# Two-layer streaming encoder on eight cores: the sample's work and the second layer's weight loads are moved around the layer boundary

### Which function is being tuned?

```
even_mixer (layer 0):  proj = rmsnorm(x) @ w_in          # u, q, k, v, g_pool, g_att, 512 columns each
    pool = multi_scale_pool(u) (windows 2/4/8/16) @ w_mix * scale
    att  = softmax(q k / 8 + bias) v                     # own 64-frame chunk and the 8 before; sample: 512 cached rows
    out  = concat(pool * silu(g_pool), att * silu(g_att)) @ w_out
odd_mixer (layer 1):   proj = rmsnorm(x) @ w_in          # q, k, v, o, z of 1024 columns each, 8 gate columns
    mLSTM, 4 heads: C, n, m carried from chunk to chunk (exponential input gate, running-max stabiliser)
    out  = layernorm(h) * gain * sigmoid(o) * silu(z) @ w_out
x = x + rmsnorm(mixer output)                            # both layers, for the prompt and for the sample
outputs: x of prompt and sample, last pool / k / v rows, C, n, m of both
```

### What does the change do?

The sample's norm, transposes and projections move from the start of round 7 into round 6, behind the last tile's projections of the same kind (the gates ga and gp stay at the start of round 7); the sample's small tiles move from `tg` to `h`. The first layer's weights get a place by kind in `WA`, so that each of k, o, z of layer 1 is loaded once the two kinds beneath it are done. `Wg`, the gate bias and the gain get tiles that live through both layers (the pool correction lies in `Wg` until tile 0 has used it) and are loaded in round 2. The sample's attention of each head pair stands behind one half output block instead of a whole one; the sample's output block stands before the last two halves, its residual before the last. Layer 0's fence no longer waits for the stores of x1d; the loads of layer 1 that read or overwrite their places wait for them one by one. In layer 1 the norm of chunk 1 (`prep(2)`) and that of chunk 2 come behind the sample's z blocks.

```diff
-EARLY_W1 = ("k", "o", "z")
+EARLY_W1 = ("o", "k", "z")
@@ after an output block, layer 0
-                after(2 if item[1] >= 4 * NMT - 4 else 3, "res", item[1])
+                after(2 if item[1] >= 4 * NMT - 8 else 3, "res", item[1])
@@ sample_items
-        items = [("pool_p", NMT - 1, 0), ("s_hT",)] + [("s_feat", kind) for kind in ("q", "k", "u", "ga", "gp")]
-        items.append(("call", ("s_cv",)))
-        items += [("s_tok", kind) for kind in ("ut", "kt", "V")]
-        items.append(("call", ("early_w1",)))
+        items = [("pool_p", NMT - 1, 0), ("s_feat", "ga"), ("s_feat", "gp"), ("call", ("s_cv",)), ("call", ("early_w1", "z"))]
@@ round_items
+        if r == NMT - 3:
+            items.append(("call", ("s_xl",)))
         if r == NMT - 2:
-            items.insert(len(items) - 3, ("call", ("s_x",)))
+            items.insert(items.index(("kt", r + 1, 2)) + 1, ("call", ("s_x",)))
+            items.insert(items.index(("k", r + 1, 0)), ("call", ("s_h",)))
+            items.insert(items.index(("k", r + 1, 1)) + 1, ("s_hT",))
+            at = items.index(("k", r + 1, 3)) + 1
+            items[at:at] = [("s_tok", "V"), ("s_feat", "k"), ("s_tok", "kt")]
+            items.insert(items.index(("q", r + 1, 1)) + 1, ("call", ("early_w1", "k")))
+            at = items.index(("u", r + 1, 3)) + 1
+            items[at:at] = [("s_feat", "q"), ("s_feat", "u"), ("s_tok", "ut")]
+            items.insert(items.index(("gp", r + 1, 1)) + 1, ("call", ("early_w1", "o")))
@@ l0_order, after the last round
-    for hp in range(4):
-        for item in items[3 * hp:3 * hp + 3]:
-            dense(item)
+
+    def s_attention(hp):
         banks.fill(("nd", "s", hp), "nd")
         step("s_pv", hp)
         if hp < 3:
...
+    def half_out():
+        while items[0][0] == "call":
+            dense(items.pop(0))
+        dense(items.pop(0))
+
+    for hp in range(4):
+        half_out()
+        s_attention(hp)
     step("late_w1", "v")
+    half_out()
+    half_out()
     for hf in range(2):
         banks.ring(("out", "s", hf))
         order.append(("out", "s", hf))
+        passed()
+    for hf in range(2):
+        step("y", "s", hf)
+    step("rms", "s")
+    half_out()
+    step("res", "s")
+    half_out()
     while later:
         passed()
-    for hf in range(2):
-        order.append(("y", "s", hf))
-    order.append(("rms", "s"))
-    order.append(("res", "s"))
@@ l1_order
             if c == "s" and s == ("k", c, 0):
+                order.append(("consts",))
+            if c == "s" and s == ("z", c, 0):
                 order.extend(prep(2, "sq") + prep(2, "h") + load(3) + load(4))
-                order.append(("consts",))
-            if c == "s" and s == ("o", c, 0):
+            if c == "s" and s == ("z", c, 1):
                 order.extend(prep(3, "sq"))
@@ fence
-                if layer == 0 and s.name in ["d_x1s"] + [...]:
+                if layer == 0 and s.name in ["d_x1s", "d_y0", "d_y1", "d_y2", "d_y3"] + [...]:
@@ first layer's weights
-            W0 = WA[:].rearrange("p (k f) -> p k f", k=8)
+            W0 = {kind: WA[:, 8 * co:8 * co + 4096].rearrange("p (k f) -> p k f", k=8) for kind, co in W0_COL.items()}
@@ GpSimd, layer 0
+                    elif s == ("pool", 2):
+                        q.wait_ge(*S["v_pool"].at(0, 3))
+                        e.memset(Wg[:], 0.0).then_inc(*S["g_set"].tick("Wg0"))
+                        q.wait_ge(*S["g_set"].now())
+                        e.dma_start(out=Wg[:, :, 0:4], in_=w1in[:, :, 5124:5128]).then_inc(*S["d_w1g"].tick(0))
+                        e.dma_start(out=Wg[:, :, 32:36], in_=w1in[:, :, 5120:5124]).then_inc(*S["d_w1g"].tick(1))
+                        sums(2, 2, uT, 512, range(3))
...
-                        q.wait_ge(*S["pe_bank"].at("s_tok", "V"))
-                        for kind in EARLY_W1:
-                            e.dma_start(out=W1[kind], in_=w1in[:, :, W1_COL[kind]:W1_COL[kind] + D]).then_inc(*S["d_w1" + kind].tick(0))
+                        kind = s[1]
+                        q.wait_ge(*S["pe_bank"].at(*{"k": ("s_tok", "kt"), "o": ("s_tok", "ut"), "z": ("s_feat", "gp")}[kind]))
+                        e.dma_start(out=W1[kind], in_=w1in[:, :, W1_COL[kind]:W1_COL[kind] + D]).then_inc(*S["d_w1" + kind].tick(0))
@@ GpSimd, layer 1
-                e.memset(Wg[:], 0.0).then_inc(*S["g_set"].tick("Wg0"))
-                q.wait_ge(*S["g_set"].now())
-                e.dma_start(out=Wg[:, :, 0:4], in_=w1in[:, :, 5124:5128]).then_inc(*S["d_w1g"].tick(0))
-                e.dma_start(out=Wg[:, :, 32:36], in_=w1in[:, :, 5120:5124]).then_inc(*S["d_w1g"].tick(1))
@@ SyncE, layer 1
+                        q.wait_ge(*S["d_y%d" % res_at(c)].in_layer(0, c))
                         e.dma_start(out=xr[:, sl2(c), :], in_=x1d[c * 128:(c + 1) * 128, :]).then_inc(*S["d_x1%d" % sl2(c)].tick(c))
                     elif kind == "in_s":
...
+                        q.wait_ge(*S["d_y0"].in_layer(0, 4 * NMT - 4))
+                        q.wait_ge(*S["d_y1"].in_layer(0, 4 * NMT - 3))
                         for hh in range(4):
                             e.dma_start(out=sCf[:, 2 * hh:2 * hh + 2, :], in_=sC[hh].rearrange("(vb p) k -> p vb k", p=128)).then_inc(*S["d_ctr0"].tick("in"))
```

More of the change, by code:

```diff
@@ L641, in build_nc @@
         gpre_t = st.enter_context(nc.sbuf_tensor("gpre_t", [128, 2, 8], F32))
+        Wg = st.enter_context(nc.sbuf_tensor("Wg", [128, 8, 36], BF16))
+        gml_t = st.enter_context(nc.sbuf_tensor("gml_t", [128, 8], F32))
+        bgc = st.enter_context(nc.sbuf_tensor("bgc", [36, 1], F32))
+        xq = st.enter_context(nc.sbuf_tensor("xq", [128, 2, D], F32))
+        hT_qT = st.enter_context(nc.sbuf_tensor("hT_qT", [128, 8, 512], BF16))
         W1 = {kind: WA[:, n * 8192:(n + 1) * 8192].rearrange("p (k f) -> p k f", k=8) for n, kind in enumerate(EARLY_W1)}
@@ L647, in fence @@
             for s in S.values():
-                if layer == 0 and s.name in ["d_x1s"] + ["d_w1" + kind for kind in EARLY_W1 + LATE_W1]:
+                if layer == 0 and s.name in ["d_x1s", "d_y0", "d_y1", "d_y2", "d_y3"] + ["d_w1" + kind for kind in EARLY_W1 + LATE_W1]:
                     continue
@@ L672, in build_nc @@
             h = sb0("h", [128, 2, D], BF16)
-            hT = sb0("hT", [128, 8, 512], BF16)
+            hT = hT_qT
             uT = sb0("uT", [128, 4, 528])
@@ L685, in build_nc @@
             ysb = sb0("ysb", [128, D])
-            xq = sb0("xq", [128, 2, D])
             junk = sb0("junk", [128, D], BF16)
@@ L690, in build_nc @@
             pscale_t = sb0("pscale_t", [128, 4])
-            corr_t = sb0("corr_t", [128, 4, 16])
+            corr_t = Wg[:].rearrange("p k f -> p (k f)")[:, 0:128].bitcast(F32).rearrange("p (g t) -> p g t", g=4)
             twos = sb0("twos", [128, 64], BF16)
@@ L702, in build_nc @@
             maskf = ysb[:, 0:256].rearrange("p (d q) -> p d q", d=2)
[L704 to L709, removed]
+            hTs = h[:, 1, 512:768].rearrange("p (k t) -> p k t", k=8)
+            qTs = h[:, 1, 768:896].rearrange("p (g t) -> p g t", g=4)
+            kTs = h[:, 1, 896:1024].rearrange("p (g t) -> p g t", g=4)
+            hf0 = h[:, 0, :].bitcast(F32)
+            uTs = hf0[:, 0:192].rearrange("p (g t) -> p g t", g=4)
+            tgs = hf0[:, 192:448].rearrange("p (k g t) -> p k g t", k=2, g=4)
+            rrs = hf0[:, 448:480]
             gaTs = gaK[:, 0, 0, 0:4 * NS].rearrange("p (c t) -> p c t", c=4)
@@ L774, in feat @@
                 def feat(key, out, kind, c, rhs):
-                    co = W0_COL[kind] + c * 128
                     for kc in range(8):
-                        i = e.matmul(out=out, lhsT=W0[:, kc, co:co + 128], rhs=rhs[:, kc, :], start=kc == 0, stop=kc == 7)
+                        i = e.matmul(out=out, lhsT=W0[kind][:, kc, c * 128:(c + 1) * 128], rhs=rhs[:, kc, :], start=kc == 0, stop=kc == 7)
                     return i
                 def tok(key, kind, lhs, nt):
-                    co = W0_COL[{"kt": "k", "ut": "u"}.get(kind, kind)]
+                    w = W0[{"kt": "k", "ut": "u"}.get(kind, kind)]
                     q.wait_ge(*w_of(kind))
@@ L784, in tok @@
                     for kc in range(8):
-                        i = e.matmul(out=bank(key)[0:nt, :], lhsT=lhs[:, kc, :], rhs=W0[:, kc, co:co + 512], start=kc == 0, stop=kc == 7)
+                        i = e.matmul(out=bank(key)[0:nt, :], lhsT=lhs[:, kc, :], rhs=w[:, kc, :], start=kc == 0, stop=kc == 7)
                     i.then_inc(*S["pe_bank"].tick(key))
@@ L997, in act0 @@
                     elif kind == "pool_p":
-                        q.wait_ge(*S["d_o0"].at("v", 3))
+                        q.wait_ge(*S["d_o0"].at("pool_s"))
                         from_bank(s, ostg[0:15, 0, :], bank(s)[0:15, :])
@@ L1015, in act0 @@
                         e.activation(out=junk[0:NS, :], in_=xr[0:NS, 0, :], func=AF.Square, scale=1.0 / 32.0, accum_out=ms[0:NS, 32:33]).then_inc(*S["a_sq"].tick("s"))
```

(44 more changed lines are left out.)

### What did one profiled run look like?

How to read it: one execution, slowest core, us unless ns; L and a number is a source line. 1 busy time by engine, 2 the same in 40 slices (tenths; PEclk the granted TensorE clock), 3 DMA queues, 4 the chain that set the end, 5 groups by cost and what they waited for, 6 DMA issues and landing times.

```text
span 1700.3 us, 31293 instructions; the slowest of 8 cores (1689.9 to 1700.3 us)
## 1 busy us (share of the span) xinstructions
PE 1505.7 (89%) x9561; PEld 777.7 (46%) x9737; DVE 1000.2 (59%) x2202; ACT 865.4 (51%) x1450; POOL 272.3 (16%) x500
## 2 busy tenths in 40 slices
PE   4699999999999977517899999999999999999994
PEld 2244444444444443303455554555545545455452
DVE  1066565665666555403467576775757757677475
ACT  3255656556565544214366455564555645555442
POOL 2021232213131222200011010110101101011010
PEclk9799999999999988858899999999999999999997
DMA  9811322332231327991111121111211112110112
GB/s 184 158 42 59 100 88 66 98 99 88 63 100 68 98 63 154 201 200 29 38 57 63 50 76 50 63 63 50 75 50 64 63 50 76 50 50 38 38 50 75
DMA packets 54995, 133.92 MB, mean 79 GB/s; under 512 B 11821, under 2 KB 23237, under 8 KB 54578
## 3 DMA queue, kind: packets, MB, share of 16 engines
q1 hardware_dynamic: 36194, 109.75, 19.3%
q0 software_dynamic: 18640, 22.17, 9.0%
HBM read 115.86 MB, written 38.21 MB: 91 GB/s over the span
## 4 chain that ended last, share of the span: by engine, by line
PE 48%; DVE 3%; issue 3%; another core or an unknown queue 2%; ACT 1%; DMA 1%; POOL 0%; DVEq 0%; ACTq 0%; POOLq 0%; SPq 0%
PE pD L1599 39%; PE pD L1574 3%; PE pR L1650 2%; PE pS L1625 1%; PE pU L1663 1%; PE pS L1663 1%; PE pR L1655 1%; PE pS L1639 1%; DVE AC L1854 1%; DMA xr<-x1d 1%; DVE sg L1925 0%; DVE AC L1866 0%; DVE gmx L1868 0%; DVE AC L1878 0%
## 5 line engine op out<-in xcount | busy, mean ns | idle before, releaser
L1599 PE MATMUL pD<-WA,hT 128*128 128x512 bf16 (+1 forms) x1540 | 376.2, 383 | 3.7 <-DVE hT L1823 0.8
L777 PE MATMUL pD<-hT,WA 128*128 128x512 bf16 x998 | 232.8, 381 | 6.5 <-DMA WA<-w0in 3.6
L1599 PEld LDWEIGHTS pD<-WA,hT 128*128 128x128 bf16 (+1 forms) x1584 | 152.1, 98 | 161.4 <-issue 12.0
L1007 ACT ACTIVATE ex<-pS 128x1024 bf16<-128x1024 f32 (+3 forms) x156 | 154.1, 988 | 53.1 <-PE pS L832 50.5
L1224 DVE TENSOR_TENSOR ex<-ex,WB 128x512 bf16<-128x512 bf16 (+2 forms) x156 | 78.2, 501 | 169.8 <-ACT ex L1007 169.6
L777 PEld LDWEIGHTS pD<-hT,WA 128*128 128x128 bf16 x1024 | 96.4, 98 | 123.2 <-issue 16.5
L785 PE MATMUL pD<-WA,hT 128*128 128x512 bf16 x527 | 129.4, 390 | 25.4 <-DMA WA<-w0in 16.2
L792 PE MATMUL pD<-W0out,mixedT 128*128 128x512 bf16 (+1 forms) x499 | 125.6, 393 | 11.2 <-DVE mixedT L1232 6.9
L1599 PE MATMUL pD<-WB,hT 128*128 128x512 bf16 (+1 forms) x513 | 131.6, 398 | 0.8
L1599 PE MATMUL pD<-hT,WB 128*128 128x512 bf16 (+1 forms) x560 | 128.4, 381 | 2.9 <-issue 2.0
L1599 PE MATMUL pD<-WB,outT 128*128 128x512 bf16 (+1 forms) x507 | 125.7, 383 | 1.0 <-issue 0.2
(11 more groups left out here) (219 smaller groups left out, 2478.5 us busy)
## 6 DMA issues: line engine op xcount, KB each, us to landing
xr<-x1d SPq DMA_DIRECT2D x32, 512.0 KB, 3.4
xq<-x1d SPq DMA_DIRECT2D x32, 512.0 KB, 4.3
yp<-xq SPq DMA_DIRECT2D x32, 512.0 KB, 2.9
xr<-xp SPq DMA_DIRECT2D x30, 512.0 KB, 4.2
xq<-xp SPq DMA_DIRECT2D x28, 512.0 KB, 5.9
x1d<-xq SPq DMA_DIRECT2D x28, 512.0 KB, 3.3
WA<-w0in POOLq DMA_DIRECT2D x6, 1024.0 KB, 41.6
WA<-w1in POOLq DMA_DIRECT2D x3, 2048.0 KB, 50.4
```

Of the source, the lines that this page charges most:

```text
L777: i = e.matmul(out=out, lhsT=W0[:, kc, co:co + 128], rhs=rhs[:, kc, :], start=kc == 0, stop=kc == 7)
L1007: e.activation(out=ex[:, b, :, c0:512], in_=pS[:, :, c0:512], func=AF.Exp, scale=0.125).then_inc(*S["a_exp"].tick(s[1:]))
L1599: i = e.matmul(out=out, lhsT=lhs, rhs=rhs, start=kc == 0, stop=kc == 7)
```

### How fast was the old version?

| what | us |
|---|---|
| runs before | 1709.97 median (1702.56, 1709.97, 1860.02) |
| the profiled execution: time, span of its slowest core | 1702.06, 1700.3 |
| TensorE busy (matmul) | 1505.7 (89%) |
| VectorE, ScalarE, GpSimd busy | 1000.2, 865.4, 272.3 |
| granted clock of TensorE, mean of the core | 0.948 |

### What was predicted before the run?

The prediction took TensorE's stand at the layer handover, bound by weight transfers, as the limit. Its terms, -36 - 5 - 4 + 7 - 8 = -46 us from about 1703 us, gave 1657 us, range 1640 to 1676.

### What happened to the run time?

The kernel now needs 1.4% less time.

The changed kernel took 1686.53 us in the median against 1707.79 us before it. In one or two of the five runs of each kernel a die ran at a lower granted clock; the ratio, 0.986 with a 95% interval of 0.9832 to 0.9888, is taken over the others, whose median for the changed kernel is 1683.57 us. That is some 24 us faster, a little over half of the forecast 46 us. The profiled execution took 1680.88 us, span 1679.1 us on its slowest core.

A forecast was written before the change was run, and what follows sets the result against it.

The forecast's parts named there:

- the term for rounds 6 and 7 of layer 0: Layer 0: the sample's projections cost about 10 us in a dense round, round 7 shortens by 12 to 15: minus 4 us.
- forecast 42 us shorter: After layer 0: minus 36 us at the gate weights, minus 5 tail, plus 7 given back, minus 8 for the clock.
- Moving 12 us of projections shortens round 7 by 12 to 15 us: Round 7: without the sample's projections, 12.2 us on TensorE with 3.3 us of waiting, it gets shorter by 12 to 15.
- In the dense round they cost about 10 us: Round 6: the sample's projections, moved into a dense round, cost about 10 us there at full clock.
- The 36 us before the gate matmul go, since the gate columns only stand in a queue and q, v and out are in early enough: Start of layer 1: TensorE's 36.0 us wait on Wg goes; q, v and out are in by about 730 us.
- the 7 us that the forecast had set aside: Layer boundary: norms and loads of chunks 0 to 2, no longer hidden, and thinner filler between attention steps: plus 7 us.
- Layer 0's tail falls from 15.6 to about 10 us: End of layer 0: no wait for the last x1d stores, output norm beneath the last output blocks: minus 5 us.
- The clock stands higher when layer 1 begins, 8 us: Start of layer 1: a shorter stand of TensorE should leave its clock higher: minus 8 us.
- The early loads stall the last two rounds: Layer 0's last two rounds: early weight loads delay stores and row loads, ScalarE stalls; about 1725 us, slower given 0.03.

### Why was the prediction wrong: the sample's projections cost time where they went and gave none back where they left?

The forecast was 46 us faster in a range of 1640 to 1676 us; the kernel became 24 us faster (1686.53 us, ratio 0.986, interval 0.9832 to 0.9888). The direction and most of the layer-1 side were right. The step that failed is the term for rounds 6 and 7 of layer 0, where the sample's projections were to cost 10 us in round 6 and to shorten round 7 by 12 to 15: forecast as a gain of 4 us, it came out as a loss. Round 7 began 9.1 us later, lasted 6.2 us longer instead of shorter, and layer 0 ended 12.6 us later. What follows layer 0 was forecast 42 us shorter and became 35.7 us shorter.

**Main cause.** Moving the sample's projections up is what lets three of the six layer-1 weight matrices land before the crowded stretch around the layer boundary. The change gains 36 us behind layer 0 (954.2 us from its end to the end of the kernel, against 989.9), and it costs 13 us inside layer 0 (its end at 717.6 us against 705.0). With the projections alone put back in round 7, and the loads of k, o and z behind them, layer 0 ended at 700.6 us, 17 us earlier than with the change, but the rest took 980.3 us and the kernel 1688.05 us. With seven eighths of k, o and z then left unloaded, the rest took 954.8 us and the kernel 1664.12 us. So 26 of the 36 us are bytes in the crowded stretch. The 17 us are the price of the new place: some 7 to 8 us in round 6, and 8 us in round 7 (67.2 against 59.0 us), of which empty places alone gave back 7. What the other 10 of the 36 us come from (the gate columns, the half output blocks, the fence, the later norms) was not taken apart.

**"Moving 12 us of projections shortens round 7 by 12 to 15 us": wrong.** I took the busy time of the projections in round 7 as time that the round would give back. The trace before showed otherwise; its round 7, with TensorE's busy time behind the length:

```profile
605.00:666.00 61.00, 45.72 (x504) 24.30 (x508) 34.28 (x61) 29.37 (x49) 16.53 (x23) 0.85 0.47 95
```

TensorE was idle for a quarter of the round, in waits for VectorE (`atk` 3.9 us, `tg` 3.3, `mixedT` 2.6, `ysb` 1.8) and for ScalarE's exponentials (3.2). The round is set by a chain through TensorE, ScalarE and VectorE, and matmuls between its links run in time that is idle anyway. With 15.8 us of matmuls added to round 7, whose results nothing reads, it lasted 69.2 instead of 67.2 us, and the kernel took the same time (1682.77 us). Round 7 lasted 61.0 us in the kernel before, with the projections in it, 59.0 us in the changed kernel with the projections put back, and 60.0 us with empty places in their stead.

**"In the dense round they cost about 10 us": about right.** They are 8.4 us of matmul there. Round 7 began at 614.3 us against 605.2 before, and 606.6 with the projections back. TensorE was busy 20.00 of 20 us in the windows around 580 us.

**Not forecast: round 7 grew by 6 us.** The order of steps is made by counting places between the attention steps: head transposes, residuals and pooling sums come so many places after what they need. With six places fewer these steps fell ahead of the attention's normalisation on VectorE; one residual there waited 3.1 us for GpSimd, and TensorE stood 5.1 us for `atk`. With six empty places put in, and no other difference, round 7 went from 67.2 to 60.0 us and the kernel to 1673.47 us (ratio to before 0.9813, interval 0.9785 to 0.9841), with TensorE's busy time (43 us) and granted clock (0.77) in the round unchanged. The order is shown as the cause; how much of it is that residual is not shown.

**"The 36 us before the gate matmul go, since the gate columns only stand in a queue and q, v and out are in early enough": right with the spread weights, and not without them.** With the gate columns loaded early and nothing else changed, the kernel took 1697.44 us (0.994, interval 0.9922 to 0.9958), some 10 us less: the gate matmul started at once, and TensorE then stood 25.87 us a few steps on, behind a 512 KB row load that landed late among the weights. The trace before had ScalarE waiting 31.81 us for that row load, at the same time as TensorE for the gate columns. In the changed kernel no stand of that size is left; 8.8 us came back in the sample's chunk, near the 7 us that the forecast had set aside. Whether the gate columns still had to be early once the weights were spread, no run shows.

**"Layer 0's tail falls from 15.6 to about 10 us": half right.** It fell to 12.4 us. The stretch from round 7 to the end of layer 0, in which the sample's attention now stands between half output blocks instead of whole ones, went from 37.5 to 36.3 us.

**"The clock stands higher when layer 1 begins, 8 us": not shown.** No run isolates it. After TensorE's long stand the granted clock lay between 0.69 and 0.91 in the windows from 765 to 840 us before, and between 0.83 and 0.89 from 740 to 820 us with the change; it was back at 1.00 from 840 and from 820 us.

**"The early loads stall the last two rounds", the forecast's way to a slower kernel: did not come.** From 540 to 686 us of the changed kernel neither TensorE nor ScalarE waited for a transfer. Layer 0 ended later for the two reasons above.

The Trainium skill, in "Perfetto Trace Analysis" under "Optimization Strategy", says that a kernel whose most-contended engine changes over time may gain from interleaving its regimes. The trace agrees, read backwards: round 7, limited by its chain, held 12 us of projections for about 1 us of its own time (61.0 against 60.0), and taking them into a round limited by TensorE cost 8 to 9 us.

### What carries over to other kernels?

Before work is moved, look at each of the two places for what limits it: work taken out of a stretch where TensorE waits for others returned next to nothing here, and in a stretch where TensorE is busy without a gap it cost all of its time. When a small load is seen to end a wait behind large ones, look whether another engine waits for another load in the same stretch, and test whether the queue or the bytes hold it, by loading it early alone; if the bytes hold it, the wait only moves to the next load. Where a program places steps by counting others, taking items out also moves those steps; keep the places when the items go.

### What did the runs show of the hardware?

The landing time of a weight load depended on what else was in flight: 2 MB took 16.1 us in the median for the three early ones, issued some 23 us apart, and 46.7 to 74.2 us (medians of k, o, z; of q and v; and out) when six were issued within 43 us. Loads from another queue suffer with them: SyncE's 512 KB row loads landed after 3.3 us in the median in the changed kernel, with a slowest of 17.6 us, and after 9.7 us with a slowest of 38.4 us when all six weights were loaded close together. With an eighth of k, o and z in that same order they were back at 3.9 us with a slowest of 19.4 us. The Trainium skill states in "DMA: Bandwidth & Descriptors", "Issuing engines are not separate DMA queues", that transfers started by ScalarE, SyncE and GpSimd run on the same 16 engines and interleave; these rows agree.

With matmuls added to round 7, which kept TensorE busy for 51.06 instead of 45.72 us in a stretch of 70 us, the mean granted clock of that stretch rose from 0.79 to 0.92. The round did not get shorter for it; as the added work and the higher clock came together, what the clock alone is worth there is not shown.
